# Every second product of a woven stage in a wide form, its two halves added by a second engine

**Profiler page.** How to read it: one execution, slowest core, us unless ns; L and a number is a source line. 1 busy time by engine, 2 the same in 40 slices (tenths; PEclk the granted TensorE clock), 3 DMA queues, 4 the chain that set the end, 5 groups by cost and what they waited for, 6 DMA issues and landing times.

```text
span 2455.8 us, 44263 instructions
## 1 busy us (share of the span) xinstructions
PE 2418.6 (98%) x16080; PEld 2215.7 (90%) x16080; DVE 1639.5 (67%) x3205; ACT 1319.2 (54%) x2060; POOL 1099.5 (45%) x452
## 2 busy tenths in 40 slices
PE   9999999999999999999999999999999999999999
PEld 8999988999999888888889898899999998888887
DVE  7465733787995666777674657347789956667776
ACT  5565545555555555454554655554555545555454
POOL 5865776787774000000067667677877730000000
PEclk9999999999999999999999999999999999999999
DMA  6543554455767666777654434544567676677775
GB/s 228 172 133 118 165 196 137 155 182 204 256 228 254 214 205 222 247 241 241 208 180 160 138 128 164 172 155 155 184 216 244 240 241 204 205 224 245 245 242 170
DMA packets 186558, 486.13 MB, mean 198 GB/s; under 512 B 14273, under 2 KB 80833, under 8 KB 181825
## 3 DMA queue, kind: packets, MB, share of 16 engines
q1 hardware_dynamic: 179808, 443.26, 54.5%
q10 hardware_dynamic: 6624, 41.16, 4.9%
HBM read 449.76 MB, written 34.60 MB: 197 GB/s over the span
## 4 chain that ended last, share of the span: by engine, by line
PE 90%; DVE 6%; ACT 2%; issue 1%; DMA 1%; SPq 0%; DVEq 0%; ACTq 0%
PE banks L846 28%; PE banks L483 13%; PE banks L485 13%; PE banks L484 13%; PE banks L512 5%; PE banks L788 5%; PE banks L817 2%; PE banks L789 2%; PE banks L513 2%; PE banks L652 1%; DVE arena L1667 1%; PE banks L751 1%; ACT w_hi L877 1%; PE banks L716 1%; PE banks L735 1%
## 5 line engine op out<-in xcount | busy, mean ns | idle before, releaser
L413 POOL TENSOR_TENSOR w_lo<-ring,w_hi 128x1024 fp32r<-128x1024 f32 x448 | 1099.3, 2463 | 898.0 <-ACT w_hi L877 897.4
L877 ACT ACTIVATE w_hi<-ring 128x1024 fp32r<-128x1024 f32 x776 | 816.7, 1056 | 414.1 <-PE banks L846 337.6
L483 PE MATMUL banks<-h_r,w_hi 128*128 128x256 f32 x2448 | 697.2, 285 | 0.9 <-ACT arena L952 0.5
L485 PE MATMUL banks<-h_r,w_lo 128*128 128x256 f32 x2448 | 692.5, 283 | 0.0
L484 PE MATMUL banks<-h_r,w_hi 128*128 128x256 f32 x2448 | 692.4, 283 | 0.0
L846 PE MATMUL banks<-w_hi,o_r 128*128 128x512 f32 x2048 | 560.1, 390 | 0.1
L483 PEld LDWEIGHTS banks<-h_r,w_hi 128*128 128x128 f32 x2448 | 469.1, 192 | 2.7 <-issue 1.8
L484 PEld LDWEIGHTS banks<-h_r,w_hi 128*128 128x128 f32 x2448 | 469.2, 192 | 0.5 <-issue 0.5
L485 PEld LDWEIGHTS banks<-h_r,w_lo 128*128 128x128 f32 x2448 | 469.1, 192 | 0.0
L846 PEld LDWEIGHTS banks<-w_hi,o_r 128*128 128x128 f32 x2048 | 379.9, 188 | 79.9 <-DVE o_r L1906 0.5
L1874 DVE TENSOR_TENSOR w_lo<-ring,w_hi 128x1024 fp32r<-128x1024 f32 x320 | 389.9, 1219 | 31.4 <-ACT w_hi L877 31.4
(11 more groups left out here) (299 smaller groups left out, 3466.4 us busy)
## 6 DMA issues: line engine op xcount, KB each, us to landing
ring<-in_stream SPq DMA_DIRECT2D x776, 512.0 KB, 3.3
gates_dram<-o_f ACTq DMA_DIRECT2D x32, 1024.0 KB, 5.5
o_f<-gates_dram SPq DMA_DIRECT2D x32, 1024.0 KB, 7.2
arena<-in_mem ACTq DMA_DIRECT2D x2, 1024.0 KB, 14.2
arena<-in_keys ACTq DMA_DIRECT2D x2, 1024.0 KB, 7.0
arena<-in_c_decay ACTq DMA_DIRECT2D x2, 768.0 KB, 5.8
x<-in_x SPq DMA_DIRECT2D x4, 256.0 KB, 6.1
out_dram<-arena SPq DMA_DIRECT2D x4, 256.0 KB, 2.1
```

What stands on the lines that cost most here:

```text
L413: pool.tensor_tensor(w_lo[:, s, :], ring[:, s, :], w_hi[:, s, :], ALU.subtract).then_inc(sem(f"low{s}"), 1)
L483: pe.matmul(out, lhs[0], rhs[0], start=first, stop=False)
L485: return pe.matmul(out, lhs[1], rhs[0], start=False, stop=last)
L877: act.activation(w_hi[:, s, :], ring[:, s, :], ACT.Copy).then_inc(sem(f"high{s}"), 1)
```

**Timings so far.**

| what | value |
|---|---|
| time, median of 3 runs | 2457.47 us (2457.18 to 2457.67) |
| profiled execution: its time / its span | 2457.6 us / 2455.8 us |
| busy over the span: PE, DVE, ACT, POOL | 98%, 67%, 54%, 45% |
| busy in 600 to 700 us (weave): PE, DVE, ACT, POOL | 100.00, 94.34, 55.65, 70.53 us |
| narrow product, L483, L484, L485 | 2448 matmuls each, mean 285, 283, 283 ns |
| wide product, L788 (512 columns), L789 (256) | 512 matmuls each, mean 397, 280 ns |
| GELU of a product in the weave, L1207 | 192, mean 385 ns |
| VectorE's addition of two halves in the main stage, L1920 | 64, mean 432 ns |

**Reference program.**

```python
s = jnp.einsum('bthpd,phnd->bthpn', q, sub_keys).astype(f32)
sv, si = lax.top_k(s, PEER_TOPK)
...
idx = (e1 * PEER_N_KEYS + e2).reshape(n_blk, PEER_TOK_BLOCK, n_sel)
gate = jax.nn.softmax(cv, axis=-1).reshape(n_blk, PEER_TOK_BLOCK, n_sel)
...
act = jax.nn.gelu(jnp.einsum('td,ted->te', hh, u_tab[ii]).astype(f32), approximate=False)
return jnp.einsum('te,ted->td', gg * act, v_tab[ii].astype(f32)).astype(hh.dtype)
```

**Change tried.** The even products of the weave use `up_wide`: the high part of the weights is multiplied with the high and the low part of the data side by side in one matmul of 512 columns, and the low part of the weights with the high part of the data in one of 256. The two halves of the bank then have to be added: ScalarE copies the second half to a new buffer, VectorE adds it to the first, and the GELU of the even product stands in ScalarE's program in the odd product's turn. VectorE's addition stands behind its work for the odd product's batches.

```diff
+        woven_half = part(27136, T)
...
-                        up(G_AHEAD + PURE + (q + 2) // SLOTS + i * (WOVEN // SLOTS), (q + 2) % SLOTS,
-                           ALONE + q + i * WOVEN, q)
+                        (up if q % 2 else up_wide)(G_AHEAD + PURE + (q + 2) // SLOTS + i * (WOVEN // SLOTS), (q + 2) % SLOTS,
+                                                   ALONE + q + i * WOVEN, q)
...
-                        gelu(G_AHEAD + PURE + (q + 2) // SLOTS + i * (WOVEN // SLOTS), (q + 2) % SLOTS, q,
-                             ALONE + q + i * WOVEN)
+                        g, s = G_AHEAD + PURE + (q + 2) // SLOTS + i * (WOVEN // SLOTS), (q + 2) % SLOTS
+                        if q % 2 == 0:
+                            used(act, l * GROUPS + g, s)
+                            act.activation(woven_half, wide_out(q)[:, 1, :], ACT.Copy).then_inc(sem("woven_low"), 1)
+                            high_part(l * GROUPS + g + 1, s)
+                        else:
+                            act.wait_ge(sem("woven_whole"), l * WOVEN + (q + i * WOVEN) // 2 + 1)
+                            act.activation(actv[:, ALONE + q - 1 + i * WOVEN, :], tile_out(0), ACT.Gelu
+                                           ).then_inc(sem("up_free"), 1)
+                            gelu(g, s, q, ALONE + q + i * WOVEN)
...
+                        if q % 2:
+                            dve.wait_ge(sem("woven_low"), l * WOVEN + (q + i * WOVEN) // 2 + 1)
+                            dve.tensor_tensor(tile_out(0), tile_out(0), woven_half, ALU.add).then_inc(sem("woven_whole"), 1)
```

**Forecast.** The prediction took TensorE to set the pace in the weave, with VectorE close behind: 2457.5 us plus 40 for doubled batches, plus 4 at the seams, minus 3 saved, gives 2498, shaded to 2495 us, range 2473 to 2511.

**After the run.** The edit cost 3.5% of the run time.

| what | before | after |
|---|---|---|
| time, median of 5 runs | 2457.67 us (2457.18 to 2458.98) | 2541.88 us (2541.59 to 2548.07) |
| ratio | | 1.0351, interval 1.0339 to 1.0363 |
| profiled execution: time / span | 2457.6 / 2455.8 us | 2546.8 / 2545.0 us |
| mean granted clock of TensorE | 0.999 | 0.992 |
| TensorE's waits for VectorE ahead of the spreads | none listed | 60.2 us |

The change makes the kernel 84 us slower. Three pieces of the page of after: the busy times, the chain of work that ended last, and the group of the spreads (busy and mean ns, then the idle time before them and what ended most of it).

What follows compares the result with a forecast made beforehand.

Steps and rivals of the forecast that it cites:

- the wide form saves only 0.05 us per product: Even products in the weave: a wide product takes 2.81 us against 2.86 us narrow, some 3 us for 56 products.
- the addition would delay the one-hots: VectorE's program in the weave: one-hots stand behind the addition, which waits for the even product and ScalarE's copy (385 ns).
- the five products per half with two batches ahead of them: Products q = 5, 10, 16, 21, 26: TensorE waits 2.2 us at even, 1.8 us at odd ones, 40 us in four halves.
- The wait between the two halves of the weave: Seam of the halves, once per layer: another 2 us of waiting, entered as 4 us in the sum.
- just fits: Single-batch products: one-hots end about 3.2 us after the even product, TensorE wants them at 3.34 us, so no wait.
- the 2498 us of the forecast's sum: Whole kernel: 2457.5 + 40 + 4 - 3 = 2498 us, before shading to 2495 us.
- a hidden lead of VectorE: Weave: an unseen lead may hide some waits; kept through doubled batches, it ends at 2454 us; chance of faster 0.04.

**Why the prediction was right in its direction and too small.**

The forecast was 2495 us, 2473 to 2511; measured were 2541.9 us. The main cause of the 84 us above the kernel before is the place of the 56 additions of two halves in VectorE's program. VectorE ran its instructions in order, so the addition, which waits for the end of an even (wide) product, held up two things that TensorE needs for its next spread but one (the multiplication of a batch's one-hots): the one-hots themselves, and the gate addition, VectorE's addition of an earlier spread's outcome to the gates. Before the change VectorE did both while the product ran. With the additions moved one batch later, the same instructions took 2465.2 us instead of 2541.9, so the place alone costs 77 us. The Trainium skill, PSUM — Partial Sum Buffer, section Engine vs sequencer instructions, states that VectorE's queue is strict first in, first out; the trace agrees: VectorE stood idle 1.33 us ahead of an addition although the spread that its next one-hots wait for was long done.

- That the wide form saves only 0.05 us per product, some 3 us in all, was right: with VectorE's addition left out the kernel took 2454.4 us against 2458.3 before. It was read from the starts of matmuls, not from busy times, where 24 times 283 ns against 8 times 397 and 8 times 280 ns would have promised 1.4 us per product. The Trainium skill, Trainium Kernel Development and Optimization, section Performance Expectations, calls matmul busy time a bad measure of how close a kernel is to roofline, because matmuls are pipelined; the trace agrees that they are, with starts 0.12 us apart for matmuls listed as 0.28 us long.
- That the addition would delay the one-hots, and that the five products per half with two batches ahead of them would each make TensorE wait about 2 us, 40 us in all, was right. With VectorE's gate addition put ahead of the addition of the halves, 20 such waits of 38.3 us in sum were left. The wait between the two halves of the weave, reckoned at 2 us per layer, showed in the whole change as two waits of 3.9 us in sum.
- The step that failed is the one that reckoned the one-hots ready 3.2 us after the even product, against the 3.34 us at which TensorE wants them, so that a product with a single batch "just fits". The one-hots were ready at 3.20 us (the next spread started at 647.06 us, they ended at 650.26). But a spread waits not only for its one-hots: it waits also for the gate addition that frees its bank, and that stands behind the one-hots, another 0.6 us. So the first spread ahead of an even product was late too, by about 0.60 us (0.59 to 0.61 by the starts of matmuls); 44 waits are of this kind, 26 us in all, and the forecast had them at nothing. With that gate addition moved ahead of the addition of the halves, they were gone and the kernel took 2508.9 us, 33 us less than the whole change.
- A second term was missing: TensorE's clock. The forecast priced waits as lost time alone, but after some of them the engine worked at half clock. A mean clock of 0.992 over 2545.0 us withholds 2545.0 x 0.008 = 20.4 us of full speed, against 2.5 us at 0.999 without the addition (2452.5 x 0.001). The difference, about 18 us, is an upper bound on what the clock cost, as part of it passes while the engine waits. With the gate addition moved ahead, the mean of 0.995 leaves 2508.3 x 0.005 = 12.5 us, 10 us more than without the addition; most of the 11 us by which that run is above the 2498 us of the forecast's sum may be this.
- The guess that a hidden lead of VectorE would take something off the sum, by which 2498 was shaded to 2495, was wrong: none showed.

Between the profiled executions of the whole change and of the one without the addition lie 2545.0 - 2452.5 = 92.5 us. Both have the same 15632 matmuls in the same order, so the distances from start to start can be set against each other one by one. Of the 92.5 us, 70.5 us lie ahead of 66 spreads: 44 are about 0.60 us late, 20 (the second of two batches) 1.6 to 2.2 us, and 2 (between the halves) 2.1 us. Another 17 us lie at other matmuls that ran wholly or in part at half clock, and 5 us are scattered over the rest. The waits listed, 60.2 us, are less than the 70.5 us because the listed end of a matmul overlaps the wait: 0.43 us are listed where the starts show 0.60.

What was left with the additions one batch later, 2465.2 against 2454.4 us without them, is 11 us. 6.6 us of waits are listed; by the starts 14 spreads are late by 8.7 us in sum, 12 of them the second of two batches and 2 between the halves. VectorE was busy 97% of the weave from 580 to 765 us; that it lacks the time there fits this, but no run shows it by itself. So in this order too the 3.9 us of the wide form are not won; the kernel stays 0.27% slower than before.

**What to carry to other kernels.**

When work is added to an engine that runs in order, what counts is the instruction in front of which it is put: with 24 us of additions (56 times 432 ns) in one place the kernel was 84 us slower than before, with the same additions one batch further on 7 us. List every wait of the instruction that the other engine needs next, the freeing of its buffer as well as its data, before you say that something just fits. And price a saving in matmuls by the distance of their starts: here 1.4 us less busy time per product were 0.05 us of time.

**What the runs showed of the hardware that was not expected.**

TensorE fell to half clock at pauses of about 2 us: after waits of 0.44 and 2.07 us around 732 to 735 us the granted clock read 0.50, and a wide product took 5.12 us instead of 2.78. It did not happen each time: after 0.44 and 2.05 us at 641 to 644 us, with the same work around them, the clock stayed at 1.00 and the product took 2.78 us. In the weaves of this execution the clock was at half in nine stretches, and each began during a wait ahead of the second of two batches or between the halves, or within 1.4 us of its end; there are 22 of these waits. With the additions one batch later, where no spread started more than 0.92 us late, and in the kernel before, whose weave has no such pauses, the clock read 1.00 all through the weave. The Trainium skill, TensorE: Matmul & The Clock Gate, section HAM oscillation — how this bites in real kernels, describes a matmul kernel whose waits for data send the engine back to half rate at every tile; the trace shows such falls too, but here at nine of 22 waits.
